# A TensorE self-wait in the middle of each own query projection and each small-keys tile

## The diff under test

A function `pause` adds one to a semaphore at the completion of a matmul, and TensorE waits for that count before its next instruction. It is called after the fourth of the eight products in each own query projection (3 times; the gates, which use the same function, do not call it) and in each small-keys tile (8 times). The three semaphores that tell of finished own projections become one that counts to 3, with the waits on it changed alike.

```diff
-        for first, n, name in ((C_QIX, 1, "qix_done"), (C_QSB, 1, "qsb_done"), (C_QSA, 1, "qsa_done"),
-                               (C_GATE, 3, "gate_done"), (C_OUT, 1, "out_first_done")):
+        for first, n, name in ((C_QIX, 3, "own_done"), (C_GATE, 3, "gate_done"), (C_OUT, 1, "out_first_done")):
...
+            paused = [0]
+
+            def pause(ins):
+
+                paused[0] += 1
+                ins.then_inc(sem("paced"), 1)
+                pe.wait_ge(sem("paced"), paused[0])
...
                     last = pe.matmul(bank(dst_bank), h_own(k), w[:, k, :], start=(k == 0), stop=(k == KC - 1))
+                    if k == KC // 2 - 1 and chunk_no < C_GATE:
+                        pause(last)
...
-            own(C_QIX, 3, "qix_done")
-            own(C_QSB, 4, "qsb_done")
-            own(C_QSA, 5, "qsa_done")
+            own(C_QIX, 3, "own_done")
+            own(C_QSB, 4, "own_done")
+            own(C_QSA, 5, "own_done")
...
                     last = pe.matmul(ps[:, SMALL_BANK[t % 3], 0:SMALL], hT[:, k, t * P:(t + 1) * P], w_s[:, k, :],
                                      start=(k == 0), stop=(k == KC - 1))
+                    if k == KC // 2 - 1:
+                        pause(last)
...
-            act.wait_ge(sem("qix_done"), 1)
+            act.wait_ge(sem("own_done"), 1)
...
-            act.wait_ge(sem("qsb_done"), 1)
+            act.wait_ge(sem("own_done"), 2)
...
-            act.wait_ge(sem("qsa_done"), 1)
+            act.wait_ge(sem("own_done"), 3)
```

## What the kernel has to compute

```python
h = rmsnorm(x, g_pre_mix[l]) * (1.0 + scale1) + shift1
proj = h @ w_in          # q_sb, k_sb, v_sb, q_sa, k_sa, v_sa, q_ix, k_ix, w_ix, gates
score = jnp.einsum('bqhs,bqh->bqs', rel, wi) * N_IDX_HEADS ** -0.5   # rel from q_ix and k_ix
_, idx = lax.top_k(score, k_sel)      # 256 keys of each query
...
x = x + gate1 * rmsnorm(y, g_post_mix[l])
...
out = top 16 of product keys for each of 8 heads; gelu(h . expert_in[e]) * g * expert_out[e], summed
```

## Where the time went without the edit

| | |
|---|---|
| time, median of 3 runs | 793.55 us |
| the profiled execution: its own time | 792.6 us |
| its span (slowest core; all cores 785.1 to 790.8) | 790.8 us |
| granted TensorE clock, mean over the span, by core | 0.932 to 0.955 |
| busy: PE, DVE, ACT, POOL | 628.8, 506.5, 173.5, 177.2 us |
| chain that ended last, by engine | PE 35%, DMA 28%, DVE 25%, issue 4%, ACT 3% |
| TensorE's idle time from 42 to 132 us | 6.0 us in six waits: 1.3 for own queries' input, 1.3 for the first small tile's, 0.6 for the second sum of squares |
| VectorE's waits from 120 to 262 us | 9.0 us for modulation weights, 2.0 us for one index score |

### Its profile

One profiled execution on the slowest core, in us unless ns is written; L12 is line 12 of the kernel. 1 busy time (PEld: TensorE's weight loads), 2 busy tenths in 40 slices (PEclk: granted clock), 3 DMA queues, 4 the chain that ended last, 5 costly groups with the idle time before them and its releaser, 6 DMA issues.

```text
span 790.8 us, 6496 instructions; the slowest of 8 cores (785.1 to 790.8 us)
## 1 busy us (share of the span) xinstructions
PE 628.8 (80%) x2196; PEld 323.1 (41%) x2196; DVE 506.5 (64%) x1069; ACT 173.5 (22%) x399; POOL 177.2 (22%) x167
## 2 busy tenths in 40 slices
PE   2899998999999899999369786686864857648665
PEld 2845654444444476546334332333321323213221
DVE  5716756999997454225487774956749567495444
ACT  1327514001031376403121110201102011020002
POOL 0100010000000112000515344153451633425410
PEclk9999999999999999999779989899897997979999
DMA  8999574317814620187899999999999999999994
GB/s 254 321 337 335 178 268 148 107 53 250 254 53 160 199 95 1 54 279 253 249 334 341 343 344 319 339 344 344 328 335 339 342 342 327 341 341 341 331 339 158
DMA packets 28691, 206.09 MB, mean 261 GB/s; under 512 B 3697, under 2 KB 3697, under 8 KB 7153
## 3 DMA queue, kind: packets, MB, share of 16 engines
q0 software_dynamic: 21312, 153.63, 57.0%
q1 hardware_dynamic: 7344, 52.04, 19.7%
q10 hardware_dynamic: 2, 0.02, 0.0%
HBM read 205.14 MB, written 0.52 MB: 260 GB/s over the span
## 4 chain that ended last, share of the span: by engine, by line
PE 35%; DMA 28%; DVE 25%; issue 4%; ACT 3%; POOL 2%; another core or an unknown queue 2%; SPq 1%; DVEq 0%; ACTq 0%; POOLq 0%
DMA kv_room<-in_experts,eid 12%; PE ps L713 11%; DMA h_room<-in_experts,eid 9%; DVE work L1115 5%; DVE small_sb L1114 5%; PE ps L388 4%; PE ps L441 3%; DVE ada_row L1062 3%; DMA ring<-in_w_ada_cols 3%; DMA ada_room<-in_experts,eid 3%; PE ps L417 2%; PE ps L620 2%; PE ps L643 2%; DMA ada_room<-in_w_ada_rest 1%
## 5 line engine op out<-in xcount | busy, mean ns | idle before, releaser
L713 PE MATMUL ps<-kv_room,h_room 128*128 128x512 f32 x232 | 114.4, 628 | 44.8 <-DVE h_room L1289 44.8
L713 PE MATMUL ps<-h_room 128*128 128x512 f32 x192 | 100.8, 668 | 53.4 <-DVE h_room L1289 53.4
L1296 DVE CUSTOM_DVE_ANT_0 kv_room<-kv_room,later 128x1024 f32<-128x1024 f32 x58 | 71.0, 1224 | 60.0 <-DMA kv_room<-in_experts,eid 59.9
L1356 POOL DMA_INDIRECT h_room<-in_experts,eid x48 | 57.3, 1194 | 157.8 <-PE ps L713 104.8
L946 ACT ACTIVATE h_room<-h_room 128x1 f32<-128x1 f32 x128 | 26.0, 203 | 293.2 <-DVE h_room L1296 293.2
L1356 POOL DMA_INDIRECT kv_room<-in_experts,eid x58 | 71.3, 1229 | 83.6 <-PE ps L713 80.1
L713 PEld LDWEIGHTS ps<-kv_room,h_room 128*128 128x128 f32 x232 | 43.2, 198 | 113.8 <-DVE h_room L1289 71.4
L1296 DVE CUSTOM_DVE_ANT_0 h_room<-h_room,later 128x1024 f32<-128x1024 f32 x48 | 58.7, 1224 | 42.1 <-DMA h_room<-in_experts,eid 42.0
L713 PEld LDWEIGHTS ps<-h_room 128*128 128x128 f32 x192 | 38.3, 211 | 112.1 <-DVE h_room L1289 73.2
L1062 DVE SCALAR_TENSOR_TENSOR ada_row<-ada_room,small_sb,ada_row 128x512 f32<-128x512 f32 x64 | 48.1, 752 | 14.6 <-DMA ada_room<-in_w_ada_rest 12.3
L1313 POOL DMA_DIRECT2D ada_room<-in_w_ada_rest x16 | 8.7, 546 | 217.2 <-DVE ada_row L1062 159.4
(11 more groups left out here) (212 smaller groups left out, 810.7 us busy)
## 6 DMA issues: line engine op xcount, KB each, us to landing
ada_room<-in_w_ada_rest POOLq DMA_DIRECT2D x16, 1024.0 KB, 6.0
ring<-in_w_gate SPq DMA_DIRECT2D x4, 2048.0 KB, 11.8
ring<-in_w_ada_cols SPq DMA_DIRECT2D x3, 2048.0 KB, 17.7
ring<-in_w_query SPq DMA_DIRECT2D x3, 2048.0 KB, 12.1
h_room<-in_xT SPq DMA_DIRECT2D x16, 256.0 KB, 18.2
ring<-in_w_up SPq DMA_DIRECT2D x2, 2048.0 KB, 12.8
ring<-in_w_out SPq DMA_DIRECT2D x2, 2048.0 KB, 8.8
ring<-in_w_qix SPq DMA_DIRECT2D x2, 1024.0 KB, 24.4
```

The costliest lines, as they stand in the source:

```text
L713: last = pe.matmul(bank(half), diag[j % DIAGS], rows[j % ROWBUFS][:, D + half * HALF:D + (half + 1) * HALF], start=(j == 0), stop=(j == NP ...
L1296: dve.tensor_tensor_reduce(in_row, in_row, h2, 1.0, 0.0, ALU.mult, ALU.add, dots[:, j:j + 1]).then_inc(sem("dot_done"), 1)
L1356: pool.indirect_dma_start(rows[j % ROWBUFS], None, I["experts"], bass.IndirectOffsetOnAxis(ap=eid[:, j:j + 1], axis=0)).then_inc(sem(f"row ...
```

## On the chip

Slower: a run takes 3.5% more time than it did.

The changed kernel took 820.76 us (median of 10 runs, 819.51 to 823.06). Beside it the kernel before took 794.46 us (median of 10, 792.68 to 851.2). The ratio is 1.0353, with a 95% interval of 1.0333 to 1.0372, so it is 3.5% slower. It is the mean of three of the changed kernel's times (820.57, 821.48 and 823.06 us) over that of the kernel before's seven from 792.68 to 794.67 us, as the others (for the kernel before 816.45, 816.53 and 851.2 us) count as slow on one half of the chip, but it does not set like against like, as every execution of the changed kernel had slow cores.

What follows compares the result with a forecast made beforehand. TensorE was taken to bound the kernel where the change acts. Pauses of 1.05 us (own projections), 2.1 us (tiles 2 to 7) and 0.2 us (tiles 0 and 1) sum to 3.35 us: 793.55 + 3.4 = 797.0 us, range 794.6 to 799.6.

Steps and rivals of the forecast that it cites:

- sum of 3.35 us: Own projections 1.05 us, tiles 2 to 7 2.1 us, tiles 0 and 1 0.2 us, added to 793.55 us.
- the silent one: Whole kernel: one time of 793.55 us assumed before the change, to which the self-waits' 3.4 us is added.
- a lower granted clock as a rival: In the tiles: pauses make the chip grant less clock, adding microseconds more; no chance of its own given.
- A self-wait at 0.35 us: Each pause on TensorE: drain and exposed weight load 0.28 us, plus a semaphore's few hundredths and slower cases, 0.35 us.
- the 467 ns between starts: Own projections: 22.40 us / 48 records; against 629 ns per record it leaves 160 ns open.
- Two of the eight self-waits in the tiles nearly free: Tiles 0 and 1: pauses fall partly into existing waits of 0.6 and 1.3 us; 0.2 us remain.
- the forecast direction by more than 0.3%: Whole kernel: slower by over 0.3%, chance 0.70; within 0.3% 0.25, faster by over 0.3% 0.05.
- That the delay would pass to the end: After the tiles: index scores, then VectorE's selection hang on TensorE's chain, so its 3.4 us delay reaches the kernel's time.
- the rival by which VectorE's later waits or the gathers of the experts take up the delay: Later waits for modulation weights or expert gathers: transfers collide less, about 794.0 us; chance of within 0.3% was 0.25.

Runs made afterwards that it cites:

- broken index scores: Changed kernel plus two awaited 8-column products between first and second pair of heads in the index scores: 812.1 us on one chip, 796.49 us (1.0053) on another.

## Afterwards

### Why the prediction was wrong

The prediction said 797.0 us, 794.6 to 799.6, by a sum of 3.35 us for eleven self-waits (places where TensorE waits for its own last product) on TensorE's path. Measured were 820.76 us.

**The main cause of the measured 26 us** is that in the first measurement all 12 executions of the changed kernel with the cores' spans on record had at least one pair of cores whose TensorE was slow. In the profiled one cores 2 and 3 were granted 0.81 of the clock from about 133 to 292 us and ended at 817 us, while the six others ended at 789 to 794 us. At 0.81, 159 us lose about 0.19 x 159 = 30 us of TensorE's work, an estimate; 24 us came out between core 2 and core 1 of that execution. The 794.46 us on the other side of the comparison is the time of a kernel that lacked this in seven of ten runs. The slower of such a pair sets the kernel's time, as the metric is the slowest core.

**Whether the change makes such pairs more frequent stays open.** The kernel before has them too, so they do not need the change, and the changed kernel also ran without them. It had no such pair in 10 executions on another chip and took 794.43 us, 1.0025 times the kernel before (1.0015 to 1.0036). On a third chip it had one in 4 of 7, the kernel before in 8 of 11. Over the three chips that ran both it is 16 of 29 executions against 17 of 36 (3 of 10, 6 of 15 and 8 of 11), and 27 of 50 for the kernel before on all chips of this kind. These sums hide that the chips disagree. In the first measurement it was 12 of 12 against 3 of 10, and on a further chip three kernels with part of the self-waits, or with filler products that delay TensorE as long without stopping it, had such a pair in 14 of 15 against 4 of 7. Together that is 26 of 27 against 7 of 17, hardly chance for independent executions. But on another chip the imbalance was turned round (0 of 10 against 6 of 15), so how a program lies in time on a given chip may matter. No run changed only that.

**The step that failed** is the silent one. The prediction took each kernel to have one time, 793.55 us, to which a cost of the change is added, and put a lower granted clock after the tiles at nothing. The runs showed such a low clock on a pair of cores for 159 us, worth 24 us. The 793.55 us came from three runs and one profile in which all cores were granted 0.99 to 1.00 from 133 to 292 us. The spread of 792.68 to 794.66 us gave no sign that the same kernel also takes 817 us. It named a lower granted clock as a rival, but as microseconds, in the tiles themselves. From 90 to 105 us, in the tiles, the clock was 1.00 before and after; it fell 21 us after the last tile.

**A self-wait at 0.35 us** was nearly right: 0.32 us in the chain, from 16 records that take 4.63 instead of 4.31 us in the tiles and 7.19 instead of 6.87 us in the own projections. That the pipeline's drain and a weight load that no longer hides make it up fits the trace, where most of it passes inside the records and only 0.17 us in three self-waits is idle time; no run separates the two. One reading on the way was off: the 467 ns between starts in the own projections is a mean that holds the slow first records (8 in 6.18 us in the changed kernel's profile), and the steady distance is 6.87 / 16, or 429 ns. The 0.35 us did not rest on it.

**Two of the eight self-waits in the tiles nearly free** was right: they fall into a wait that was there before. From the end of the own projections to the start of the next stage (the other keys) core 2 took 109.91 - 65.31 = 44.60 us before and 112.28 - 65.73 = 46.55 us after. That is 1.95 us more, or six waits of 0.32 us. TensorE's old wait of 0.6 us for the second sum of squares is gone, and that sum starts as long after the own projections as before (15.1 us).

**The sum of 3.35 us** was a little too high. Cores without low clock ended 2.8 us later on the one chip (790.03 against 787.19 us, means) and 2.7 us later on the other (791.33 against 788.67 us). With the tiles' waits alone it was 2.2 us, with those of the own projections alone 1.3 us. Nine of the eleven self-waits at 0.32 us would be 2.9 us. Medians of like executions (both without a low-clock pair, or both with one) differ by 2.1 to 4.5 us, as they rest on the slowest of eight cores: 794.43 against 792.33 us and 797.58 against 793.04 us without low clock on the two chips, 820.59 against 817.55 us with it. So the small cost is near its forecast size, but the forecast direction by more than 0.3% came true in the measurement through the low clock and not through the sum, which is luck: like against like the ratio was 1.0025 (1.0015 to 1.0036) and 1.0039 (0.9999 to 1.008).

**That the delay would pass to the end** was right: of these 2.9 us, 2.7 and 2.8 are there at the end, so the rival by which VectorE's later waits or the gathers of the experts take up the delay did not come.

### What to carry to other kernels

Here a self-wait of TensorE in a dense f32 stream cost 0.32 us, and what lay on the critical path (2.9 us for nine) arrived at the end nearly whole (2.7 and 2.8 us). Before a difference of some per cent is put down to a change, look at the spans and granted clocks of all cores: if identical programs on different cores differ by as much as the two kernels do, compare the cores without a low clock with each other, here +2.7 us instead of +26 us. A comparison on one chip with ten runs each and an interval of 0.2% can still be about which kernel met the low clock. Here only further chips showed it: the same two kernels gave 1.0353 in the first measurement and 1.0025 on another chip.

### What the runs showed of the hardware

The clock fell in pairs of cores. In five pairs with traces of the long stretch (one of the changed kernel, two with the self-waits of the tiles alone, one with those of the own projections alone, one with filler products) it fell to 0.81 for 159 to 160 us, with the same length on both cores, and ended at 291.5 to 293.7 us. The moment it fell is tied to the program: 20.4 us after the later core of the pair began the stage of the other keys, in all five, and that is 0.4 us after this core took up the index-score products again. Core 2 of the changed kernel, timeline, TensorE (start us, us, engine, line, op, shapes, count, idle before):

```profile
128.31 3.70 PE L478 MATMUL ps<-kv_room,q_room 64*128 64x512 f32 x16 [0.72 <-ACT kv_room L834]
132.29 2.31 PE L478 MATMUL ps<-kv_room,q_room 64*128 64x512 f32 x8 [0.28 <-ACT kv_room L839]
```

Work begins again at 132.29 us and the clock falls at 132.71 us.

Nearness in time goes with it. The ten traces from the other chips than the one with short stretches show 40 pairs of cores. In 11 of them the two cores began the stage of the other keys within 0.5 us of each other, each counted from its own start; in 29 they were 0.64 us or more apart. All five lowered pairs are among the 11 and none among the 29. That is not enough by itself, as six near pairs were not lowered. In three of these at least one core waited 0.7 us or more for VectorE among its index-score products (0.3 us at most in the five), and in two the break put there stopped both. The sixth had neither: on the chip where the changed kernel took 794.43 us its cores 4 and 5 were 112.44 and 112.16 us into their spans at the stage's start, with the same unbroken products, and held 1.00. So pairs whose two cores were close together in time, both in unbroken index-score products, were lowered in five of six cases, all others in none of 34. This was seen after the fact, no run tests it, and what trips the low clock was not settled. That the low stretches of the kernel before are of the same kind is read from their spans and clocks alone (813.4 and 814.9 us at 0.917 and 0.913, for example), since no trace of one was taken.

On one chip the trace of the kernel with the broken index scores has the same level in stretches of 15 us (cores 4 to 7) and mostly about 5 us (cores 0 to 3), spread from 51 to 371 us and again alike in both cores of a pair. The kernel before took 810.89 us there, 2% more than the 792.33 to 794.39 us that it took on the other chips (medians) in executions without a low-clock pair.
